# Moving weight-split and block-sum work of the FFN between GpSimd, ScalarE and VectorE

## The diff under test

- The high parts of the FFN's up slots (all but the first three of each layer) and of slots 1, 5 and 2 of the down weights are made by ScalarE, which takes them after the first tap of the unit three slots earlier. GpSimd makes only their low parts, piece by piece behind ScalarE.
- All four block sums of the down weights are made by VectorE: the first ahead of the convolution of the last but one unit of a part, the third and second ahead of that of the last unit, the fourth after the low part of slot 6. The low part of slot 7 moves ahead of the taking of products 5 and 2.
- The quarters of the down weights go to other buffers: 12 to `w_third`, sent before the last two up slots, 22 to the second raw buffer, and 21 to `w_chain` once slot 5 is split.

```diff
-    def add(self, kk, nn, pieces):
+    def take_slot(self, kk, nn, r, need, lo_by_pool, hi_by_act):
+
+        n = len(self.slots)
+        self.slots.append((kk, nn, r, need))
+        self.lo_by_pool.append(int(lo_by_pool))
+        self.hi_by_pool.append(int(not hi_by_act))
+        if hi_by_act:
+            self.highs[n] = self.acts
+            self.acts += kk * nn // PIECE
+
+    def add(self, kk, nn, pieces, hi_by_act=False):
 
         n, r = len(self.slots), self.turn
         need = self.fetch(n, r, kk, nn, pieces)
-        self.slots.append((kk, nn, r, need))
-        self.by_pool.append(1)
+        self.take_slot(kk, nn, r, need, True, hi_by_act)
...
-    def add_group(self, kk, quarters):
+    def add_first_quarter(self, kk, quarter):
+
+        return self.fetch(len(self.slots), THIRD, kk, 512, [(0, quarter)])
+
+    def add_group(self, kk, quarters, arrived_12):
 
         g = Group(self, len(self.slots), kk, self.turn)
-        g.arrived = {}
+        g.arrived = {"12": arrived_12}
         g.arrived["11"] = self.fetch(g.first, g.a, kk, 512, [(0, quarters["11"])])
-        g.arrived["12"] = self.fetch(g.first + 1, g.b, kk, 512, [(0, quarters["12"])])
-        g.arrived["22"] = self.fetch(g.first + 3, RAW, kk, 512, [(0, quarters["22"])])
-        self.slots += [(kk, 512, None, None)] * 7
-        self.by_pool += [1, 1, 1, 0, 0, 0, 0]
-        self.free[g.a] = [(self.split_done, self.nth(g.slot("1"))), (self.combined, g.sums + kk)]
-        g.arrived["21"] = self.fetch(g.first + 2, g.a, kk, 512, [(0, quarters["21"])])
-        self.free[g.a] = [(self.split_done, self.nth(g.slot("2"))), (self.combined, g.sums + 4 * kk)]
-        self.free[g.b] = [(self.lo_by_dve, g.lows + 2)]
-        self.free[RAW] = [(self.lo_by_dve, g.lows + 3)]
-        self.combinations, self.acts, self.dves = g.sums + 4 * kk, g.highs + 4 * kk, g.lows + 4
-        self.turn = g.b
+        g.arrived["22"] = self.fetch(g.first + 1, g.b, kk, 512, [(0, quarters["22"])])
+        for m in Group.ORDER:
+            self.take_slot(kk, 512, None, None, m in Group.SPLIT_BY_POOL, True)
+        self.free[CHAIN] = [(self.split_done, self.nth(g.slot("5")))]
+        g.arrived["21"] = self.fetch(g.first + 2, CHAIN, kk, 512, [(0, quarters["21"])])
+        self.free[g.a] = [(self.lo_by_dve, g.lows + 1), (self.summed, g.sums + 2 * kk)]
+        self.free[THIRD] = [(self.lo_by_dve, g.lows + 2)]
+        self.free[g.b] = [(self.lo_by_dve, g.lows + 3)]
+        self.combinations, self.sums, self.dves = g.combined + 2 * kk, g.sums + 2 * kk, g.lows + 4
+        self.turn = g.a
         self.groups[g.first] = g
...
+    def high(self, act, n):
+
+        kk, nn, r, need = self.slots[n]
+        size = kk * nn
+        act.wait_ge(self.used, n - SPLIT + 1)
+        act.wait_ge(self.loaded[r], need)
+        for c in range(0, size, PIECE):
+            act.activation(self.hi[:, n % SPLIT, c:c + PIECE], self.raw[:, r, c:c + PIECE], ACT.Copy).then_inc(self.hi_by_act, 1)
+
+    def low(self, pool, n, raw):
+
+        kk, nn, _, _ = self.slots[n]
+        hi, lo = self.hi[:, n % SPLIT, :], self.lo[:, n % SPLIT, :]
+        for i in range(kk * nn // PIECE):
+            c = slice(i * PIECE, (i + 1) * PIECE)
+            pool.wait_ge(self.hi_by_act, self.highs[n] + i + 1)
+            ins = pool.tensor_tensor(lo[:, c], raw[:, c], hi[:, c].bitcast(F32), ALU.subtract)
+        ins.then_inc(self.split_done, 1)
...
+    SPLIT_BY_POOL = ("1", "5", "2")
     LATE = ("6", "7", "3", "4")
 
     def __init__(self, weights, first, kk, a):
         self.W, self.first, self.kk, self.a, self.b = weights, first, kk, a, 1 - a
-        self.sums, self.highs, self.lows = weights.combinations, weights.acts, weights.dves
+        self.combined, self.sums, self.lows = weights.combinations, weights.sums, weights.dves
 
     def slot(self, m):
         return self.first + self.ORDER.index(m)
 
     def quarter(self, buffer, k):
-        return self.W.third[k] if buffer == RAW else self.W.raw[:, buffer, k * 512:k * 512 + 512]
-
-    def chain(self, k):
-        return self.W.chain[:, k * 512:k * 512 + 512]
+        if buffer == THIRD:
+            return self.W.third[k]
+        whole = self.W.chain if buffer == CHAIN else self.W.raw[:, buffer, :]
+        return whole[:, k * 512:k * 512 + 512]
+
+    def source(self, m, k):
+        return self.quarter({"1": self.a, "6": self.a, "7": THIRD, "3": self.b}.get(m, CHAIN), k)
 
     def gpsimd(self, pool):
 
-        W, kk = self.W, self.kk
-        pool.wait_ge(W.loaded[self.a], self.arrived["11"])
-        W.halve(pool, self.slot("1"), W.raw[:, self.a, 0:kk * 512])
-        pool.wait_ge(W.loaded[self.b], self.arrived["12"])
+        W = self.W
+        W.low(pool, self.slot("1"), W.raw[:, self.a, :])
+        W.low(pool, self.slot("5"), W.chain)
+        W.low(pool, self.slot("2"), W.chain)
+
+    def first_sum(self, dve):
+
+        W = self.W
+        dve.wait_ge(W.loaded[THIRD], self.arrived["12"])
+        dve.wait_ge(W.loaded[self.a], self.arrived["11"])
         if self.lows:
-            pool.wait_ge(W.lo_by_dve, self.lows)
+            dve.wait_ge(W.lo_by_dve, self.lows)
+        for k in range(self.kk):
+            dve.tensor_tensor(self.quarter(CHAIN, k), self.quarter(THIRD, k), self.quarter(self.a, k), ALU.subtract).then_inc(W.combined, 1)
+
+    def third_sum(self, dve):
+
+        W = self.W
+        dve.wait_ge(W.loaded[self.b], self.arrived["22"])
+        dve.wait_ge(W.combined, self.combined + self.kk)
+        for k in range(self.kk):
+            third = self.quarter(THIRD, k)
+            dve.tensor_tensor(third, self.quarter(self.b, k), third, ALU.subtract).then_inc(W.combined, 1)
+
+    def second_sum(self, dve):
+
+        W = self.W
+        dve.wait_ge(W.split_done, W.nth(self.slot("1")))
+        for k in range(self.kk):
+            dve.wait_ge(W.combined, self.combined + self.kk + k + 1)
+            a = self.quarter(self.a, k)
+            dve.tensor_tensor(a, self.quarter(THIRD, k), a, ALU.add).then_inc(W.summed, 1)
+
+    def fourth_sum(self, dve):
+
+        W = self.W
+        dve.wait_ge(W.split_done, W.nth(self.slot("2")))
+        dve.wait_ge(W.summed, self.sums + self.kk)
+        for k in range(self.kk):
+            chain = self.quarter(CHAIN, k)
+            dve.tensor_tensor(chain, self.quarter(self.a, k), chain, ALU.subtract).then_inc(W.summed, 1)
+
+    def high(self, act, m):
+
+        W, n, kk = self.W, self.slot(m), self.kk
+        act.wait_ge(W.used, n - SPLIT + 1)
+        if m in "12":
+            act.wait_ge(*{"1": (W.loaded[self.a], self.arrived["11"]), "2": (W.loaded[CHAIN], self.arrived["21"])}[m])
         for k in range(kk):
-            pool.tensor_tensor(self.chain(k), self.quarter(self.b, k), self.quarter(self.a, k), ALU.subtract).then_inc(W.combined, 1)
-        pool.wait_ge(W.combined, self.sums + kk)
-        W.halve(pool, self.slot("5"), W.chain[:, 0:kk * 512])
-        pool.wait_ge(W.loaded[self.a], self.arrived["21"])
-        W.halve(pool, self.slot("2"), W.raw[:, self.a, 0:kk * 512])
-        pool.wait_ge(W.loaded[RAW], self.arrived["22"])
-        pool.wait_ge(W.split_done, W.nth(self.slot("5")))
-        for k in range(kk):
-            pool.tensor_tensor(self.chain(k), self.quarter(RAW, k), self.chain(k), ALU.subtract).then_inc(W.combined, 1)
-        for k in range(kk):
-            pool.tensor_tensor(self.quarter(self.b, k), self.quarter(RAW, k), self.quarter(self.b, k), ALU.subtract).then_inc(W.combined, 1)
-        pool.wait_ge(W.lo_by_dve, self.lows + 1)
-        for k in range(kk):
-            pool.wait_ge(W.combined, self.sums + kk + k + 1)
-            pool.tensor_tensor(self.chain(k), self.chain(k), self.quarter(self.a, k), ALU.subtract).then_inc(W.combined, 1)
-
-    def source(self, m, k):
-        return self.quarter({"7": self.b, "3": RAW}[m], k) if m in "73" else self.chain(k)
-
-    def high(self, act, m):
-
-        W, n, i = self.W, self.slot(m), self.LATE.index(m)
-        act.wait_ge(W.used, n - SPLIT + 1)
-        if m == "3":
-            act.wait_ge(W.loaded[RAW], self.arrived["22"])
+            if m in "57":
+                act.wait_ge(W.combined, self.combined + (kk if m == "7" else 0) + k + 1)
+            if m in "64":
+                act.wait_ge(W.summed, self.sums + (kk if m == "4" else 0) + k + 1)
+            act.activation(W.parts(n)[0][:, k, :], self.source(m, k), ACT.Copy).then_inc(W.hi_by_act, 1)
+
+    def low(self, dve, m):
+
+        W, n = self.W, self.slot(m)
+        hi, lo = W.parts(n)
         for k in range(self.kk):
-            if m != "3":
-                act.wait_ge(W.combined, self.sums + self.kk * (1 + "674".index(m)) + k + 1)
-            act.activation(W.parts(n)[0][:, k, :], self.source(m, k), ACT.Copy).then_inc(W.hi_by_act, 1)
-
-    def low(self, dve, m):
-
-        W, n, i = self.W, self.slot(m), self.LATE.index(m)
-        for k in range(self.kk):
```

(81 more changed lines are left out.)

## What the kernel has to compute

```python
def conv_ffn(xn, w_up, conv_w, conv_b, w_down):   # w_up [1024, 5632], w_down [2816, 1024]
    u = xn @ w_up
    s = u.shape[1]
    up = jnp.pad(u, ((0, 0), (CONV_WIDTH - 1, 0), (0, 0)))
    c = conv_b
    for j in range(CONV_WIDTH):
        c = c + conv_w[j] * up[:, j:j + s]
    val, gate = jnp.split(c, 2, axis=-1)
    return (jax.nn.silu(gate) * val) @ w_down
```

## Baseline

| | |
|---|---|
| median of 3 runs | 1778.32 us (1776.79 to 1780.09) |
| the profiled execution: its own time, its span | 1780.11 us, 1778.3 us |
| TensorE (PE) busy | 1716.6 us, 97% of the span |
| weight loads (PEld) | 1387.6 us, 78% |
| VectorE (DVE) | 1136.7 us, 64% |
| GpSimd (POOL) | 1114.0 us, 63% |
| ScalarE (ACT) | 642.4 us, 36% |
| mean granted TensorE clock | 0.986 |

### Its profile

One profiled execution on the slowest core, in us unless ns is written; L12 is line 12 of the kernel. 1 busy time (PEld: TensorE's weight loads), 2 busy tenths in 40 slices (PEclk: granted clock), 3 DMA queues, 4 the chain that ended last, 5 costly groups with the idle time before them and its releaser, 6 DMA issues.

```text
span 1778.3 us, 25085 instructions
## 1 busy us (share of the span) xinstructions
PE 1716.6 (97%) x9548; PEld 1387.6 (78%) x9548; DVE 1136.7 (64%) x2133; ACT 642.4 (36%) x1388; POOL 1114.0 (63%) x1090
## 2 busy tenths in 40 slices
PE   9999999999999999999989989899999998998996
PEld 7876787797699777788768768697777986886784
DVE  6997734875633555437766765857773579369468
ACT  4636423214413444323212222356563333123124
POOL 8534556553185634358977978685344688879773
PEclk9999999999999999999999999999999999999998
DMA  6322223222332311133233224142212240430521
GB/s 189 106 70 101 67 79 94 71 84 50 109 101 81 118 48 48 48 88 102 72 95 103 86 75 121 51 133 72 72 48 72 72 131 31 135 119 24 141 73 48
DMA packets 174600, 152.46 MB, mean 86 GB/s; under 512 B 5720, under 2 KB 149464, under 8 KB 174480
## 3 DMA queue, kind: packets, MB, share of 16 engines
q1 hardware_dynamic: 172304, 148.32, 27.3%
q10 hardware_dynamic: 2176, 2.53, 0.4%
HBM read 147.65 MB, written 2.14 MB: 84 GB/s over the span
## 4 chain that ended last, share of the span: by engine, by line
PE 80%; DVE 15%; ACT 3%; issue 1%; DMA 0%; POOL 0%; SPq 0%; DVEq 0%; ACTq 0%
PE ps L428 65%; DVE w_lo L281 2%; DVE ffn_a_lo L2838 2%; DVE ffn_cv L2817 2%; PE ps L2363 2%; PE ps L2398 2%; PE ps L2383 2%; DVE h L2684 2%; DVE ffn_cv L2831 1%; PE ps L1830 1%; PE ps L499 1%; PE ps L1808 1%; ACT ffn_cv L2777 1%; DVE ffn_cv L2853 1%; DVE ffn_cv L2855 1%
## 5 line engine op out<-in xcount | busy, mean ns | idle before, releaser
L188 POOL TENSOR_SCALAR w_hi<-w_raw 128x512 fp32r<-128x512 f32 x468 | 289.3, 644 | 605.1 <-PE ps L428 605.1
L192 POOL TENSOR_TENSOR w_lo<-w_raw,w_hi 128x512 fp32r<-128x512 f32 x468 | 624.1, 1365 | 10.1
L428 PE MATMUL ps<-x_hi,w_hi 128*128 128x512 f32 (+2 forms) x1432 | 532.4, 372 | 0.8 <-DVE x_lo L700 0.4
L428 PE MATMUL ps<-x_hi,w_lo 128*128 128x512 f32 (+2 forms) x1432 | 522.5, 365 | 0.0
L428 PE MATMUL ps<-x_lo,w_hi 128*128 128x512 f32 (+2 forms) x1432 | 522.0, 365 | 0.0
L428 PEld LDWEIGHTS ps<-x_hi,w_hi 128*128 128x128 f32 (+1 forms) x1432 | 269.3, 188 | 60.8 <-issue 16.5
L428 PEld LDWEIGHTS ps<-x_hi,w_lo 128*128 128x128 f32 (+1 forms) x1432 | 269.3, 188 | 44.1
L428 PEld LDWEIGHTS ps<-x_lo,w_hi 128*128 128x128 f32 (+1 forms) x1432 | 269.6, 188 | 40.1
L2817 DVE SCALAR_TENSOR_TENSOR ffn_cv<-ps,col,ffn_cv 128x510 f32<-128x510 f32 (+1 forms) x176 | 131.8, 749 | 139.6 <-ACT ffn_cv L2777 134.9
L428 PE MATMUL ps<-w_hi,ffn_a_hi 128*128 128x512 f32 x308 | 128.5, 417 | 43.2 <-DVE ffn_a_lo L2838 29.0
L2777 ACT ACTIVATE ffn_cv<-ps,col 128x512 f32<-128x512 f32 x88 | 63.5, 772 | 193.0 <-PE ps L428 193.0
(11 more groups left out here) (394 smaller groups left out, 2864.8 us busy)
## 6 DMA issues: line engine op xcount, KB each, us to landing
w_raw<-w_up SPq DMA_DIRECT2D x88, 512.0 KB, 5.2
w_raw<-od_w_in SPq DMA_DIRECT2D x12, 1024.0 KB, 5.1
w_raw<-w_down SPq DMA_DIRECT2D x12, 1024.0 KB, 4.9
w_raw<-w_in_fox SPq DMA_DIRECT2D x10, 1024.0 KB, 5.4
w_raw<-w_in_dil SPq DMA_DIRECT2D x10, 1024.0 KB, 5.2
w_raw<-w_out SPq DMA_DIRECT2D x8, 1024.0 KB, 5.1
w_raw<-ev_w_in SPq DMA_DIRECT2D x6, 1024.0 KB, 5.6
w_third<-w_down SPq DMA_DIRECT2D x18, 256.0 KB, 5.3
```

What stands on the lines that cost most here:

```text
L188: ins = pool.tensor_scalar(hi[:, c:min(c + PIECE, size)], raw[:, c:min(c + PIECE, size)], 1.0, 1.0, ALU.mult, ALU.mult)
L192: ins = pool.tensor_tensor(lo[:, c:min(c + PIECE, size)], raw[:, c:min(c + PIECE, size)], hi[:, c:min(c + PIECE, size)].bitcast(F32), ALU. ...
L428: mm = pe.matmul(o, l, r, start=start and i == 0, stop=stop and i == 2, skip_group_check=again)
```

## Measured

Change in run time: -2.7%.

| | before | after |
|---|---|---|
| median of 4 runs | 1779.09 us (1776.79 to 1780.09) | 1731.19 us (1729.91 to 1731.79) |
| ratio | | 0.9732, 95% interval 0.9715 to 0.9748 |
| profiled execution, span | 1778.3 us | 1730.0 us |
| mean granted TensorE clock | 0.986 | 0.996 |

The account below looks back on a forecast made before the run. TensorE was taken to bound the FFN stages, idling only at transitions; 3.5 us in each of four eight-unit parts and 4 us in each six-unit part gave 22 us, 24 with the clock: 1754 us, between 1743 and 1769.

Parts of the forecast that it names:

- TensorE idles only at the transitions, 52 us in all, and GpSimd's interference sets how long: Six up-to-down transitions in the FFN: weight loads wait 52 us, ended by a VectorE chain that GpSimd slows.
- Alone, the four 128x256 activation sums save nearly 4 us and their three low parts 2 to 2.5 us: Uncontended tail behind the last convolution: these savings outweigh its later start, so activations come about 1.5 us sooner.
- The next two low parts of weights, less the fourth sums, bring another 2 us: After the activations: two low parts of down weights save 2.2 us each, less 2.5 us for the fourth sums.
- the 2.1 us for GpSimd: TensorE's wait for GpSimd ahead of the wait for the activations; ending it was claimed to be worth nothing more.
- The eight sums ahead of the last convolution delay it by 4.5 us: VectorE at a part's end: eight added sums, 5 us, make the last convolution start some 4.5 us later.
- The granted clock may rise; 2 us for it: TensorE's clock: shorter idling may lift it, so 24 us is taken off where the transitions sum to 22 us.
- 3.5 us for each eight-unit part, 4 us for each six-unit part: Gain per transition: 3.5 us in four eight-unit parts; 4 us in six-unit parts, where eight sums shrink to six.
- The way to the other side: sums that meet GpSimd at 1.3 us each, slot 2 late: Counter-case at the transitions: contended sums and late slot 2 weights lose 2 us a part, 1790 us; slower had 0.06.
- the sum had 22: Gains over all eight-unit and six-unit parts added up to 22 us, before anything for the clock.

## Afterwards

### Why the prediction had the cause and half of the size

The main cause of the measured 48 us: at each of the six transitions from up units to down products, TensorE waited for a chain of VectorE, and that chain ran at about half its speed because GpSimd did tensor work beside it. The change leaves GpSimd idle for 22 us of a transition. With nothing altered but idle sums put back on GpSimd in five of the six, sums that no other engine waits for, the changed kernel went from 1731 to 1785 us. The second cause is GpSimd's own work on a slot. With the sums moved but the high parts left on GpSimd the kernel took 1752 us, and TensorE waited 19.9 us for GpSimd's low part of slot 2. The kernel before had no such wait (slot 2 was ready at 883.7 us there and at 888.1 here); it comes from the new buffers, and the high parts on ScalarE take it away. With the high parts moved but the sums left it took 1770 us and the wait for the activations stayed (29.8 us). The halves alone gain 9 and 27 us, both at once 48.

Step by step:

- *TensorE idles only at the transitions, 52 us in all, and GpSimd's interference sets how long.* Right, by the run with idle sums (1731 to 1785 us). The 52 us were summed over the weight loads; before the matmuls themselves the idle time fell from 43.2 to 10.7 us.
- *Alone, the four 128x256 activation sums save nearly 4 us and their three low parts 2 to 2.5 us.* Right, a little low: from the start of the last convolution to the end of the last low part it is 8.9 us in place of 15.8, 6.9 us less.
- *The next two low parts of weights, less the fourth sums, bring another 2 us.* Right: the product of slot 7 starts 8.2 us earlier, at 897.46 in place of 905.64, and 6.0 us of that come with the activations, which leaves 2.2. In both kernels VectorE's queue sets this start, so TensorE's stops ahead of it, the 2.1 us for GpSimd too, add nothing, as the prediction had it.
- *The eight sums ahead of the last convolution delay it by 4.5 us.* This is the step that failed. It starts 0.86 us later. The sums themselves cost what was said, 4.8 us. But the prediction took the start of this convolution, only 0.41 us behind the work before it, as fixed, and applied the relief only to what follows. The pair before was just as slowed: VectorE came to the last but one convolution at 868.73 before and at 865.73 after, although four sums had been put ahead of it. The low part behind that convolution then ended at 872.2 in place of 875.7, so most of the eight sums fitted into time that had been lost to GpSimd. The activations came 6.0 us sooner and not 1.5. This step alone is 3.6 of the 4.7 us by which the first transition beat its forecast up to slot 7 (8.2 in place of 3.5). In the third transition, of six units, the convolution starts 19.4 us earlier than before, by just the lead that the first two parts had won, so there the sums delay it not at all.
- *The granted clock may rise; 2 us for it.* Right, a little low: 3 us. The larger figure, 15 us less busy time for the same products, is not what the clock was worth. From 872 to 912 us the granted clock was 0.91 before and 1.00 after. In the first transition TensorE used to stop for 2.6 us, and from 1 us after it had started again it ran at half clock, 1.2 of 2.4 GHz, until its next stop. That stop, 1.2 us, ended with VectorE's low part of slot 6, so at full clock TensorE would only have waited longer. What the clock moved is the matmuls behind the start of slot 7's product, at half clock from 906.7 to 910.0 us before and at full clock after. From that start to the next part the lead of the changed kernel over the one before grew by 1.4 us in each eight-unit part. In each six-unit part it shrank by 1.3 us: there the changed kernel stops 2.3 us ahead of slot 7's product, in place of 0.4, and its matmuls behind it run at half clock. Over the six transitions 45 us were won up to the start of slot 7's product, where the sum had 22, and 3 us behind it, where it had 2.
- *3.5 us for each eight-unit part, 4 us for each six-unit part.* ScalarE took up the first up product of the second part at 934.78 us before and at 925.19 after, that of the third at 1071.57 and at 1052.14: the lead grew by 9.6 and then 9.8 us. The 9.6 us can be seen in the stretch from 872 to 912 us: TensorE was busy 32.69 us of it and then 38.66, 6.0 us, and 0.09 of clock over 40 us is 3.6 us. The second FFN's eight-unit parts gained 9.8 us each. The six-unit parts gained 4.4 us each, by the start of the last matmul of the down products (1167.14 us before and 1143.31 after in the first FFN, 1767.70 and 1719.90 in the second), near the forecast, but made up otherwise: 5.7 us up to slot 7's product, less 1.3 behind it. So the eight-unit parts held nearly all of the missing size.
- *The way to the other side: sums that meet GpSimd at 1.3 us each, slot 2 late.* Not with both halves in: the sums ran at 0.60 to 0.63 us in every transition (in the first, the eight fell between two low parts of GpSimd), and slot 2 was ready at 882.0. But each showed up when half of the change was undone. With the high parts back on GpSimd, three of the sums took 4.08 us in place of 1.89, and slot 2 came at 888.1 us.

With GpSimd's idle sums 1.56 us apart on average, VectorE's 128x256 sums took 1.40 to 1.51 us in place of 0.42, and its instructions with a PSUM operand did not change. The Trainium skill, in SBUF — State Buffer, "SBUF: two separate sides", states that a VectorE instruction with two SBUF inputs and a GpSimd instruction that reads SBUF lock each other out of a shared port pair, each for a whole instruction. By that rule a short VectorE sum waits for one GpSimd instruction and costs about as much as that, and the trace agrees.

At the two levels of the clock the matmuls here start 0.43 and 0.23 us apart. The Trainium skill, in TensorE: Matmul & The Clock Gate, "Wait — 56ns, not 53.3ns?", has 426.7 ns cold (1.2 GHz) and 215.7 ns warm (2.4 GHz) for 512 columns back to back; the traces agree with the first and are some 5% longer at the second.

What stays open: how much of the gain the new order of VectorE's work behind slot 6, and the earlier buffers, bring by themselves. No run took them apart. The run with idle sums bounds it from one side only: with them the changed kernel loses more (54 us) than the change had won (48 us), probably since VectorE now has more on the chain that GpSimd can slow; so order and buffers win nothing while GpSimd works beside that chain.

### What to carry to other kernels

When one engine slows another, do not apply the relief only to the last few instructions: walk the slowed engine's whole queue back to where it last waited for something else, since work moved onto it may fit into time that interference had been taking. Count moved work by who is active at that moment, and not by the engine's share of the span; a VectorE with more instructions can be busy for less time. And where TensorE stops for a few us, look at the matmuls behind the stop, but price their lower clock only where no further stop follows that another engine ends: here it took 15 us of busy time and was worth 3 us.

### What the runs showed of the hardware that was not expected

- After a stop of only 2.6 us of the weight loads the clock fell, and it fell late: the first four matmuls behind the stop ran at full rate and the next ones at half. The stop before it, 2.1 us of the weight loads up to 875.8, was followed by matmuls 0.23 us apart, and so was the stop behind it, 1.9 us up to 897.8, though it followed matmuls at half rate. In the run with idle sums, behind a stop of 5.4 us, the matmuls ran at half rate at once. The kernel before at 892 us:

```profile
891.95 0.50 PE L428 MATMUL ps<-w_hi,ffn_a_hi 128*128 128x512 f32 x1 [2.22 <-DVE ffn_a_lo L2838]
...
892.76 0.39 PE L428 MATMUL ps<-w_hi,ffn_a_hi 128*128 128x512 f32 x1
892.99 0.58 PE L428 MATMUL ps<-w_hi,ffn_a_lo 128*128 128x512 f32 x1
893.37 0.63 PE L428 MATMUL ps<-w_lo,ffn_a_hi 128*128 128x512 f32 x1
```

- The interference is not symmetric in cost. VectorE's 128x256 sum went from 0.42 to 1.40 us (3.3 times), while GpSimd's 128x512 sums beside it took 1.56 us each and alone, in slot low parts, 1.26 (5.04 us for four). VectorE's 128x512 low parts of the activations beside them went from 1.89 to 5.09 us for three (2.7 times), so the shorter instruction suffered more, which fits that each pays for a whole GpSimd instruction.
